# Prompt attention over a latent cache: V held in TensorE, probabilities scaled before they are turned

## The chip, the cores and the metric

The kernel runs on one core of a Trainium2 chip. It is one program: two layers of a model, for a prompt of 1024 tokens and for one new token of each of 8 sequences. The metric is the time of one execution on the device in microseconds (us), taken as a median of several runs. Engines are named as in the profile: PE is TensorE's matmul, PEld its weight load, DVE is VectorE, ACT is ScalarE, POOL is GpSimd, SP is SyncE. Everything is float32.

## The reference, cut to what matters

Only the prompt's attention in the first layer is touched. There are 8 heads, 1024 query positions in 8 blocks of 128, and keys of 64 + 32 numbers (a part of each head from the latent row, and a rotated part that all heads share). The reference works in the latent space; the kernel multiplies the latent rows out into keys and values per head, which is the same result:

```
s = q_lat . c_kv + q_pe . k_pe            # = q_nope . (w_uk c_kv) + q_pe . k_pe
s = s * (64 + 32) ** -0.5
s = where(k_pos <= q_pos, s, -inf)
p = softmax(s)
mla_out[h] = (p . c_kv) . w_uv[h]         # = p . (c_kv w_uv[h]),  64 numbers per head and position
out = concat(mla_out, gla_out) @ w_out
```

The softmax divides by the sum of a row. It makes no difference to the result whether the probabilities are divided by it or the finished output.

## The kernel before, in words

The program is written engine by engine; each engine carries out its own list in order, and waits on semaphores. There is no planner: the order of the lists is the order of the code. The stage in question is `pe_mla`, `act_mla` and `dve_mla`. An engine enters it when all three have left the stage before (phase 8), and the decode attention over cached pages (`pe_pages` and the others) begins when all three have left it (phase 9). Only the first two page gathers of that decode, which POOL issues, are allowed to start with this stage.

A unit is one head with one query block i. It needs the key blocks 0 to i, so it is 128 x (i+1) wide: from 128 to 1024. `MU` lists the 64 units, head by head, and within a head in the order of `QORDER`: 0, 7, 1, 6, 2, 5, 3, 4. For each unit u:

- `scores` (PE, L1304): the query block is stationary, 96 x 128, and the keys KH move, in pieces of at most 512 columns, into one of two pairs of PSUM banks (0-1 or 2-3).
- `mask` (DVE, L1397): one instruction adds the causal mask, writes the sum to SBUF as SP_ and gives the maximum of each row; a small one (L1400) makes the negative scaled maximum.
- `soft` (ACT, L1368): the exponential in place, with the sum of each row.
- `turn` (PE, L1316): i+1 transposes of 128 x 128 into PSUM banks 4-5, of which there is one set.
- `finish` (DVE): the inverse of the row sums (L1409), then the copy of the turned blocks to SBUF as PT (L1414).
- `values` (PE, L1328): the turned probabilities are stationary, 128 x 128, and 64 columns of V move; i+1 matmuls add up in bank 6 or 7.
- `output` (ACT, L1364): the result, scaled by the inverse, goes to O, positions in partitions.

Each float32 matmul of scores, values and keys is recorded as two passes, each with its weight load; a transpose is one.

`keys` makes the 64 x 1024 keys of a head (PE, L1289, four matmuls into banks 4-5; DVE copies them, L1387). KH has two buffers, so the keys of head h+2 are made after the last unit of head h. SP_, the maxima and the sums have two buffers, PT one.

The lists of the loop before are, for unit u: PE scores(u+1), turn(u), values(u-1); ACT exponential of u, output(u-2); DVE mask(u+1), inverse(u), copy(u). After the last unit PE turns O into the layout that the projection needs, in 32 transposes (L1352), and DVE copies them to MO (L1427).

Of the kernel before, what the change touches and what calls it, by code (L numbers as in the profile page):

```python
# [23 lines left out]
P = 128  # L24
D, SEQ, DEC = 1024, 1024, 8
T = SEQ + DEC
# [39 lines left out]
def build(nc, io):  # L66
    ctx = ExitStack()
    with ctx:
# [7 lines left out]
        def sem(name):  # L76
            return ctx.enter_context(nc.semaphore(name))

        def at(off, *dims):
            n = int(np.prod(dims))  # L80
            v = arena[:, off:off + n]
            if len(dims) == 2:
                v = v.rearrange("p (a b) -> p a b", a=dims[0])
            elif len(dims) == 3:
                v = v.rearrange("p (a b c) -> p a b c", a=dims[0], b=dims[1])
            return v
# [1110 lines left out]
                ins = dve.tensor_scalar(dst, src, GK ** -0.5, None, ALU.mult)  # L1197
            ins.then_inc(gs_o, 1)

        KVROW = [at(A_TMP + NH * T + q * KVD, KVD) for q in range(2)]  # L1200
        r_ps, r_cp, d_ps = (sem(x) for x in ("r_ps", "r_cp", "d_ps"))
        row_out = [sem("row_out0"), sem("row_out1")]
# [47 lines left out]


        V = at(A_GV, NT + 1, 512)
        o = A_TMP + NH * T
        KH = [at(o + q * SEQ, SEQ) for q in range(2)]; o += 2 * SEQ
        assert o <= A_END
        SP_ = [at(A_PB + T_CQ * T + q * SEQ, SEQ) for q in range(2)]
        PT = at(A_PB + T_CQ * T + 2 * SEQ, SEQ)
        O = at(A_PB + T_GQ * T, NT, 512)
        o = A_CONST + CONST_SIZE - 64
        m_max, m_neg, m_sum, m_inv = (at(o + 2 * q, 2) for q in range(4))  # L1260
        v_ps, v_cp, kh_ps, kh_cp, kh_pe = (sem(x) for x in ("v_ps", "v_cp", "kh_ps", "kh_cp", "kh_pe"))
        m_s, m_mask, m_p, m_t, m_tc, m_o, m_oc = (
            sem(x) for x in ("m_s", "m_mask", "m_p", "m_t", "m_tc", "m_o", "m_oc"))

        QORDER = [i for q in range(NT // 2) for i in (q, NT - 1 - q)]
        MU = [(h, i) for h in range(NH) for i in QORDER]

        def pe_mla_values(pe, units):
            for tt in units:
# [9 lines left out]
                dve.wait_ge(v_ps, tt + 1)  # L1279
                dve.tensor_copy(V[:, tt, :], ps[:, 6 + tt % 2, :]).then_inc(v_cp, 1)  # L1280

        def pe_mla(pe):
            def keys(h):

                if h >= 2:
                    pe.wait_ge(m_tc, NT * (h - 1))
                for c in range(2):
                    for k in range(2):
                        mm = pe.matmul(ps[0:64, 4 + c, :], w_uk[:, k, h * 64:h * 64 + 64],  # L1289
                                       PB[:, T_CKV + k, c * 512:(c + 1) * 512], start=(k == 0), stop=(k == 1))  # L1290
                mm.then_inc(kh_ps, 1)

            def scores(u):
                h, i = MU[u]
                if u % NT == 0:
                    pe.wait_ge(kh_cp, h + 1)
                if h < 2 and u % NT == 0:
                    pe.wait_ge(kh_pe, 2)
                if u >= 2:
                    pe.wait_ge(m_mask, u - 1)  # L1300
                nk = (i + 1) * P
                for c in range(0, nk, 512):
                    w = min(512, nk - c)
                    mm = pe.matmul(ps[:, 2 * (u % 2) + c // 512, 0:w], QH[0:96, h, i * P:(i + 1) * P],  # L1304
                                   KH[h % 2][0:96, c:c + w], start=True, stop=True)
                mm.then_inc(m_s, 1)

            def turn(u):
                h, i = MU[u]
                pe.wait_ge(m_p, u + 1)  # L1310
                if u % NT == 0:
                    pe.wait_ge(kh_cp, h + 2 if h + 1 < NH else h + 1)
                if u:
                    pe.wait_ge(m_tc, u)
                for j in range(i + 1):
                    mm = pe.transpose(ps[:, 4 + j // 4, (j % 4) * P:(j % 4) * P + P], SP_[u % 2][:, j * P:(j + 1) * P],  # L1316
                                      ident[:, :])
                mm.then_inc(m_t, 1)

            def values(u):  # L1320
                h, i = MU[u]
                pe.wait_ge(m_tc, u + 1)
                if u == 0:
                    pe.wait_ge(v_cp, NT)
                if u >= 2:
                    pe.wait_ge(m_oc, u - 1)
                for j in range(i + 1):
                    mm = pe.matmul(ps[:, 6 + u % 2, 0:64], PT[:, j * P:(j + 1) * P], V[:, j, h * 64:h * 64 + 64],  # L1328
                                   start=(j == 0), stop=(j == i))
                mm.then_inc(m_o, 1)  # L1330

            keys(0)
            for u, (h, i) in enumerate(MU):
                if u == 0:
                    scores(0)
                    pe.wait_ge(kh_cp, 1)
                    keys(1)
                if u + 1 < len(MU):
                    scores(u + 1)
                turn(u)  # L1340
                if u:
                    values(u - 1)
                if u % NT == NT - 1 and h + 2 < NH:
                    keys(h + 2)
            values(len(MU) - 1)
            pe.wait_ge(m_oc, len(MU))

            for tt in range(NT):
                if tt >= 4:
                    pe.wait_ge(mo_c, tt - 3)  # L1350
                for f in range(4):
                    mm = pe.transpose(ps[:, tt % 4, f * P:(f + 1) * P], O[:, tt, f * P:(f + 1) * P], ident[:, :])  # L1352
                mm.then_inc(mo_t, 1)
            leave("pe", pe)

        mo_t, mo_c = sem("mo_t"), sem("mo_c")
        MO = at(A_END - 4 * T, 4, T)

        def act_mla(act):
            def output(u):  # L1360
                h, i = MU[u]
                act.wait_ge(m_o, u + 1)
                act.wait_ge(m_iv, u + 1)
                act.mul(O[:, i, h * 64:h * 64 + 64], ps[:, 6 + u % 2, 0:64], m_inv[:, u % 2:u % 2 + 1]).then_inc(m_oc, 1)  # L1364

            for u, (h, i) in enumerate(MU):
                act.wait_ge(m_ng, u + 1)
                act.activation(SP_[u % 2][:, 0:(i + 1) * P], SP_[u % 2][:, 0:(i + 1) * P], ACT.Exp,  # L1368
                               bias=m_neg[:, u % 2:u % 2 + 1], scale=MLA_SCALE,
                               accum_out=m_sum[:, u % 2:u % 2 + 1]).then_inc(m_p, 1)  # L1370
                if u >= 2:
                    output(u - 2)
            output(len(MU) - 2)
            output(len(MU) - 1)
            act.wait_ge(m_oc, len(MU))
            leave("act", act)

        m_ng, m_iv = sem("m_ng"), sem("m_iv")
# [1 line left out]
        def dve_mla(dve):  # L1380
            for q in range(2):
                dve.wait_ge(row_out[q], 16 * (NT // 2))
            for q in range(2):
                dve.tensor_copy(KH[q][64:96, :], PB[64:96, T_MISC, 0:SEQ]).then_inc(kh_pe, 1)
            def keys(h):
                dve.wait_ge(kh_ps, h + 1)
                dve.tensor_copy(KH[h % 2][0:64, :].rearrange("p (c t) -> p c t", c=2), ps[0:64, 4:6, :]).then_inc(kh_cp, 1)  # L1387

            def mask(u):
                h, i = MU[u]  # L1390
                nk = (i + 1) * P
                dve.wait_ge(m_s, u + 1)
                if u >= 2:
                    dve.wait_ge(m_t, u - 1)
                    dve.wait_ge(m_p, u - 1)
                pv = ps[:, 2 * (u % 2):2 * (u % 2) + 2, :].rearrange("p a b -> p (a b)")[:, 0:nk]
                dve.tensor_tensor_reduce(SP_[u % 2][:, 0:nk], pv, causal[:, SEQ - nk:SEQ], 1.0, NEG, ALU.add, ALU.max,  # L1397
                                         m_max[:, u % 2:u % 2 + 1]).then_inc(m_mask, 1)
                dve.wait_ge(m_mask, u + 1)
                dve.tensor_scalar(m_neg[:, u % 2:u % 2 + 1], m_max[:, u % 2:u % 2 + 1], -MLA_SCALE, None,  # L1400
                                  ALU.mult).then_inc(m_ng, 1)

            def finish(u):
                h, i = MU[u]
                nk = (i + 1) * P
                dve.wait_ge(m_p, u + 1)
                if u >= 2:
                    dve.wait_ge(m_oc, u - 1)
                dve.reciprocal(m_inv[:, u % 2:u % 2 + 1], m_sum[:, u % 2:u % 2 + 1]).then_inc(m_iv, 1)  # L1409
                dve.wait_ge(m_t, u + 1)  # L1410
                if u >= 1:
                    dve.wait_ge(m_o, u)
                pv = ps[:, 4:6, :].rearrange("p a b -> p (a b)")[:, 0:nk]
                dve.tensor_copy(PT[:, 0:nk], pv).then_inc(m_tc, 1)  # L1414

            keys(0)
            mask(0)
            keys(1)
            for u, (h, i) in enumerate(MU):
                if u + 1 < len(MU):  # L1420
                    mask(u + 1)
                finish(u)
                if u % NT == NT - 1 and h + 2 < NH:
                    keys(h + 2)
            for tt in range(NT):
                dve.wait_ge(mo_t, tt + 1)
                dve.tensor_copy(MO[:, :, tt * P:(tt + 1) * P], ps[:, tt % 4, :].rearrange("p (f t) -> p f t", f=4)).then_inc(mo_c, 1)  # L1427
            dve.wait_ge(mo_c, NT)
            leave("dve", dve)


        NGRP = DEC * NG
        GW = GP * KVD
        QW = GW // 4
        KV = [at(o, GP, KVD) for o in (A_TMP, A_RING, A_TOP, A_TOP + GW)]
        o = A_TOP + 2 * GW
# [1418 lines left out]
```

## Time and profile before

| | us |
|---|---|
| median of 3 runs | 3666.47 (3664.84 to 3669.62) |
| the profiled execution, its own time | 3665.12 |
| its span, first to last instruction | 3663.2 |
| mean granted clock of TensorE over the span | 0.965 |

The rows come from one execution that the hardware profiler recorded. Its span is 1.9 us shorter than its own time. A page gives busy time per engine over the whole span; a table by windows gives it for a stretch, with the granted clock (1.0 is 2.4 GHz, and the chip grants either that or half of it, so 0.96 is a mean over time). Matmuls overlap each other and their ends are modelled, so rates are read from the distance of starts, not from their lengths.

### The profile page before, as it was taken

How to read it: one execution, taken by the hardware profiler on the slowest of the kernel's cores; microseconds unless marked ns; L12 is line 12 of the kernel's file. 1: busy time of each engine (PE TensorE's matmuls, PEld its weight loads, DVE VectorE, ACT ScalarE, POOL GpSimd, SP SyncE). 2: the span in 40 equal slices, each digit the busy share in tenths (PEclk: the TensorE clock that was granted, in tenths of full speed). 3: DMA queues.
4: the chain of work that ended last, by engine and by line, in shares of the span. 5: the costliest groups of instructions: out<-in, count | busy, mean ns of one | idle time of the engine just before them, and what ended most of it. 6: DMA issues, size and time to landing. Idle time of an engine off the chain costs nothing. (4 is left out here: it accounts for less than half of the span.)

```text
span 3663.2 us, 44774 instructions
## 1 busy us (share of the span) xinstructions
PE 3403.8 (93%) x18200; PEld 2498.2 (68%) x18200; DVE 1722.7 (47%) x3701; ACT 630.1 (17%) x1628; POOL 62.8 (2%) x90
## 2 busy tenths in 40 slices
PE   9999889767989999999989999999877999999997
PEld 5675556545558777776877867767653777777676
DVE  0216455687254333457751223224565433335777
ACT  1214233233120000000120111112223000000002
POOL 0000000011000000000000000000000000000000
PEclk9999799899999999999999999999987999999998
DMA  3120100397321111011221111212210111111122
GB/s 133 35 58 1 62 17 1 141 352 300 124 69 47 46 46 46 34 60 64 95 81 41 63 53 51 91 37 83 92 35 23 46 46 42 39 46 60 64 85 103
DMA packets 63528, 266.55 MB, mean 73 GB/s; under 512 B 6288, under 2 KB 24728, under 8 KB 52352
## 3 DMA queue, kind: packets, MB, share of 16 engines
q1 hardware_dynamic: 55072, 176.94, 14.0%
q0 software_dynamic: 8288, 87.30, 6.3%
q8 instruction: 114, 1.87, 0.2%
q14 instruction: 54, 0.44, 0.0%
HBM read 246.29 MB, written 17.93 MB: 72 GB/s over the span
## 5 line engine op out<-in xcount | busy, mean ns | idle before, releaser
L512 PE MATMUL ps<-arena 128*128 128x344 f32 (+1 forms) x4928 | 1081.2, 383 | 13.8 <-ACT arena L553 12.0
L512 PEld LDWEIGHTS ps<-arena 128*128 128x128 f32 x4928 | 831.7, 191 | 264.5 <-issue 23.2
L759 PE MATMUL ps<-arena 128*128 128x344 f32 (+1 forms) x2464 | 539.5, 381 | 1.5 <-DVE arena L678 1.5
L759 PEld LDWEIGHTS ps<-arena 128*128 128x128 f32 x2464 | 414.6, 190 | 127.2 <-DVE arena L678 3.4
L1937 PE MATMUL ps<-arena 128*128 128x344 f32 x1152 | 352.8, 463 | 15.5 <-ACT arena L352 5.7
L1937 PEld LDWEIGHTS ps<-arena 128*128 128x128 f32 x1152 | 219.7, 194 | 134.5 <-issue 24.5
L216 PE MATMUL ps<-arena 128*128 128x344 f32 x672 | 198.7, 459 | 8.7 <-DMA arena<-in_w_a 8.7
L1948 PE MATMUL ps<-arena 128*128 128x256 f32 (+1 forms) x864 | 206.3, 395 | 0.0
L1948 PEld LDWEIGHTS ps<-arena 128*128 128x128 f32 (+1 forms) x864 | 178.8, 263 | 23.4 <-issue 6.0
L555 ACT ACTIVATE arena<-arena 128x688 f32<-128x688 f32 (+1 forms) x88 | 55.7, 633 | 756.4 <-DVE arena L617 756.4
L216 PEld LDWEIGHTS ps<-arena 128*128 128x128 f32 x672 | 129.5, 193 | 77.2 <-DMA arena<-in_w_a 8.7
L1649 DVE STREAM_TRANSPOSE arena<-arena 128x1152 f32<-128x1152 f32 x128 | 167.4, 1351 | 19.9 <-DMA arena<-in_cache,arena 19.9
L2076 ACT ACTIVATE arena<-arena 128x128 f32<-128x128 f32 (+1 forms) x192 | 84.0, 439 | 275.5 <-DVE arena L2120 275.5
L1523 PE MATMUL ps<-arena 128*32 128x128 f32 x2304 | 79.1, 298 | 55.8 <-DVE arena L1649 55.8
L374 PE MATMUL ps<-arena 128*128 128x344 f32 x384 | 113.6, 458 | 0.8 <-DVEq L155 0.8
L2112 DVE TENSOR_TENSOR arena<-ps,arena 128x256 f32<-128x256 f32 (+1 forms) x96 | 48.0, 542 | 139.1 <-PE ps L2034 91.3
L1523 PEld LDWEIGHTS ps<-arena 128*32 128x32 f32 x2304 | 69.1, 120 | 64.7 <-DVE arena L1649 63.5
L591 DVE TENSOR_TENSOR arena<-arena 128x512 f32<-128x512 f32 x44 | 30.4, 691 | 153.1 <-DMA arena<-in_w_fi 153.1
L374 PEld LDWEIGHTS ps<-arena 128*128 128x128 f32 x384 | 73.8, 192 | 39.5 <-issue 1.5
L1988 DVE COPY arena<-ps 128x344 f32<-128x344 f32 x36 | 18.5, 516 | 172.6 <-PE ps L1937 172.5
L614 DVE TENSOR_TENSOR arena<-arena,ps 128x344 f32<-128x344 f32 (+1 forms) x88 | 37.2, 423 | 109.0 <-PE ps L512 109.0
L617 DVE TENSOR_TENSOR arena<-arena,ps 128x344 f32<-128x344 f32 (+1 forms) x88 | 37.2, 423 | 108.9 <-PE ps L512 108.9
(321 smaller groups left out, 3670.5 us busy)
## 6 DMA issues: line engine op xcount, KB each, us to landing
arena<-in_w_fi SPq DMA_DIRECT2D x44, 1024.0 KB, 4.8
arena<-in_w_fo SPq DMA_DIRECT2D x16, 1536.0 KB, 6.3
arena<-in_w_fo SPq DMA_DIRECT2D x16, 1280.0 KB, 5.6
arena<-in_w_out_a SPq DMA_DIRECT2D x24, 512.0 KB, 3.5
arena<-in_w_qk SPq DMA_DIRECT2D x24, 512.0 KB, 3.5
arena<-in_c SPq DMA_DIRECT2D x6, 2048.0 KB, 11.7
arena<-in_x SPq DMA_DIRECT2D x6, 1376.0 KB, 10.1
arena<-in_w_a SPq DMA_DIRECT2D x14, 512.0 KB, 3.5
```

What stands on the lines that cost most here:

```text
L216: mm = pe.matmul(ps[:, 3 * u + c, 0:C], w[:, k, :], X[:, k, chunk(c)], start=(k == 0), stop=(k == KD - 1))
L374: mm = pe.matmul(ps[:, 3 * u + s // 2 % 3, 0:C], w[:, k, :], rhs(k)[:, chunk(c)], start=(k == 0), stop=(k == kt - 1))
L512: mm = pe.matmul(ps[:, BANK[p], 0:HALF[s]], prod[j][p][0], prod[j][p][1], start=(j == 0), stop=(j == 3))
L555: act.activation(GATE[:, 0:2 * HALF[s]], GATE[:, 0:2 * HALF[s]], ACT.Silu).then_inc(st_g, 1)
L614: dve.tensor_tensor(v, u, bank["p7"], ALU.add).then_inc(st_e, 1)
L759: mm = pe.matmul(ps[:, BANK[p], 0:HALF[s]], prod[p][0], prod[p][1], start=(j == 0), stop=(j == NKP - 1))
L1523: mm = pe.matmul(ps[32 * j:32 * j + 32, n % 2, 0:P], QBD[n // NG % 2][:, cb, :], KVT[(4 * n + j) % 8][:, :, cb * 32:cb * 32 + 32], start=( ...
L1649: dve.transpose(KVT[(4 * n + q) % 8], KV[n % 4][:, 4 * q:4 * q + 4, :]).then_inc(kt_done, 1)
L1937: mm = pe.matmul(ps[:, b, 0:C], w[:, k, :], X[:, k, chunk(c)], start=(k == 0), stop=(k == KD - 1))
L1948: mm = pe.matmul(ps[0:P if tt < NT else DEC, b, 0:256], X[:, k, block_slice(g, tt)], w[:, k, :], start=(k == 0), stop=(k == KD - 1))
L2076: act.activation(DS[n % 2][:, j, 0:nk], DS[n % 2][:, j, 0:nk], ACT.Exp, bias=DMX[:, n % 2, j:j + 1], scale=DIL_SCALE, accum_out=s[:, 260 + ...
L2112: dve.tensor_tensor(DS[n % 2][:, a::2, 0:nk], ps[:, a, :].rearrange("p (b k) -> p b k", k=2 * P)[:, :, 0:nk], BIAS[i % 2][:, a::2, 2 * P - ...
```

## The change

Four things change in the stage, together.

- Values: V becomes stationary (128 x 64, one head), and the turned probabilities move (128 columns). Two heads with the same block are worked as a pair, the one into PSUM partitions 0-63, the other into 64-127. The result is already in the layout of MO, so the closing transposes of O and their copies are left out.
- The probabilities are multiplied by the inverse sums in SBUF by ACT (`norm`), before the turn; the output is then a plain copy, once per pair.
- `MU` runs over pairs of heads: both heads of a pair for each block of `QORDER`. KH and SP_ get four buffers, PT two. Keys of the next pair are made after units 5 and 11 of 16.
- The lists become, for unit u: PE turn(u), scores(u+2), after every second unit values of the pair, at times keys; ACT scaling(u+1), exponential(u+2), for odd u the output of the pair before; DVE inverse(u+1), mask(u+2), copy(u), at times keys.

The diff, cut to its core:

```diff
-        MU = [(h, i) for h in range(NH) for i in QORDER]
+        MU = [(h, i) for hp in range(0, NH, 2) for i in QORDER for h in (hp, hp + 1)]
+        KEYS_AT = {5: 0, 11: 1}
...
             def turn(u):
                 h, i = MU[u]
-                pe.wait_ge(m_p, u + 1)
-                if u % NT == 0:
-                    pe.wait_ge(kh_cp, h + 2 if h + 1 < NH else h + 1)
+                pe.wait_ge(m_n, u + 1)
+                pe.wait_ge(kh_cp, made[0])
                 if u:
                     pe.wait_ge(m_tc, u)
...
+            def values(w):
+                h, i = MU[2 * w]
+                pe.wait_ge(m_tc, 2 * w + 2)
...
+                for j in range(i + 1):
+                    for q in range(2):
+                        mm = pe.matmul(ps[64 * q:64 * q + 64, 6 + w % 2, 0:P], V[:, j, (h + q) * 64:(h + q) * 64 + 64],
+                                       PT[q][:, j * P:(j + 1) * P], start=(j == 0), stop=(j == i))
+                mm.then_inc(m_o, 1)
+
+            keys(0)
+            pe.wait_ge(kh_cp, 1)
+            keys(1)
+            scores(0)
+            scores(1)
+            for u, (h, i) in enumerate(MU):
+                turn(u)
+                if u + 2 < len(MU):
+                    scores(u + 2)
+                if u % 2:
+                    values(u // 2)
+                if u % 16 in KEYS_AT and h + 2 < NH:
+                    keys(h - h % 2 + 2 + KEYS_AT[u % 16])
...
-            for tt in range(NT):
-                if tt >= 4:
-                    pe.wait_ge(mo_c, tt - 3)
-                for f in range(4):
-                    mm = pe.transpose(ps[:, tt % 4, f * P:(f + 1) * P], O[:, tt, f * P:(f + 1) * P], ident[:, :])
-                mm.then_inc(mo_t, 1)
...
+            def norm(u):
+                h, i = MU[u]
+                act.wait_ge(m_iv, u + 1)
+                act.mul(SP_[u % 4][:, 0:(i + 1) * P], SP_[u % 4][:, 0:(i + 1) * P], m_inv[:, u % 4:u % 4 + 1]).then_inc(m_n, 1)
...
+            soft(0)
+            soft(1)
+            norm(0)
+            for u in range(len(MU)):
                 if u + 1 < len(MU):
+                    norm(u + 1)
+                if u + 2 < len(MU):
+                    soft(u + 2)
+                if u % 2 and u > 1:
+                    output(u // 2 - 1)
...
+            def inverse(u):
+                dve.wait_ge(m_p, u + 1)
+                dve.reciprocal(m_inv[:, u % 4:u % 4 + 1], m_sum[:, u % 4:u % 4 + 1]).then_inc(m_iv, 1)
 
             def finish(u):
...
                 dve.wait_ge(m_t, u + 1)
-                if u >= 1:
-                    dve.wait_ge(m_o, u)
+                if u >= 2:
+                    dve.wait_ge(m_o, u // 2)
...
-                dve.tensor_copy(PT[:, 0:nk], pv).then_inc(m_tc, 1)
+                dve.tensor_copy(PT[u % 2][:, 0:nk], pv).then_inc(m_tc, 1)
...
             for u, (h, i) in enumerate(MU):
                 if u + 1 < len(MU):
-                    mask(u + 1)
+                    inverse(u + 1)
+                if u + 2 < len(MU):
+                    mask(u + 2)
                 finish(u)
```

`made` counts the heads whose keys PE has issued, so every turn waits until DVE has copied them out of the banks that it shares with them.

## Rows read from the trace of the kernel before

**Rows 1.** The page: the span, and busy time, share and instructions of each engine.
```profile
span 3663.2 us, 44774 instructions
PE 3403.8 (93%) x18200; PEld 2498.2 (68%) x18200; DVE 1722.7 (47%) x3701; ACT 630.1 (17%) x1628; POOL 62.8 (2%) x90
```
**Rows 2.** Windows: us, PE, PEld, DVE, ACT, POOL busy, clock, DMA share, GB/s.
```profile
446.80:684.90 238.10, 210.92 (x1152) 141.73 (x1152) 127.66 (x338) 70.38 (x192) 2.53 (x2) 0.96 0.05 21
680.00:720.00 40.00, 24.81 (x475) 20.12 (x477) 30.29 (x39) 8.70 (x37) 3.75 (x4) 0.74 0.58 225
720.00:900.00 180.00, 125.19 (x2840) 91.14 (x2829) 147.60 (x159) 68.38 (x293) 24.36 (x26) 0.97 0.90 346
```
**Rows 3.** The stage by line: form and count, busy us, mean ns, idle before, releaser.
```profile
L1304 PE MATMUL ps<-arena 96*128 96x512 f32 (+3 forms) x192 | 79.0, 522 | 1.3 <-DVE arena L1387 1.3
L1328 PE MATMUL ps<-arena 128*128 128x64 f32 x576 | 72.1, 271 | 1.0 <-DVE arena L1414 1.0
L1368 ACT ACTIVATE arena<-arena 128x128 f32<-128x128 f32 (+3 forms) x64 | 49.5, 773 | 144.9 <-DVE arena L1400 144.9
L1414 DVE COPY arena<-ps 128x128 f32<-128x128 f32 (+3 forms) x64 | 48.5, 757 | 49.7 <-PE ps L1328 49.6
```
**Rows 4.** The stage by line, shapes apart: masks, copies and exponentials, narrowest and widest.
```profile
L1397 DVE CUSTOM_DVE_ANT_0 arena<-ps,arena 128x128 f32<-128x128 f32 x8 | 2.3, 282 | 0.6 <-PE ps L1304 0.6
L1397 DVE CUSTOM_DVE_ANT_0 arena<-ps,arena 128x1024 f32<-128x1024 f32 x8 | 9.8, 1225 | 5.8 <-PE ps L1304 5.8
L1414 DVE COPY arena<-ps 128x128 f32<-128x128 f32 x8 | 2.3, 289 | 0.0
L1414 DVE COPY arena<-ps 128x1024 f32<-128x1024 f32 x8 | 9.8, 1224 | 9.8 <-PE ps L1328 9.8
L1368 ACT ACTIVATE arena<-arena 128x128 f32<-128x128 f32 x8 | 3.2, 401 | 14.4 <-DVE arena L1400 14.4
L1368 ACT ACTIVATE arena<-arena 128x1024 f32<-128x1024 f32 x8 | 9.2, 1148 | 58.2 <-DVE arena L1400 58.2
```
**Rows 5.** Timeline of one unit: start us, us, engine, line, operation, count [idle before].
```profile
474.15 0.59 PE L1304 MATMUL ps<-arena 96*128 96x512 f32 x1
474.64 0.85 PE L1316 MATMUL ps<-arena 128*128 128x128 f32 x6
474.78 0.69 DVE L1397 CUSTOM_DVE_ANT_0 arena<-ps,arena 128x512 f32<-128x512 f32 x1 [0.29 <-PE ps L1304]
475.32 0.78 PE L1328 MATMUL ps<-arena 128*128 128x64 f32 x6
475.59 0.16 DVE L1409 RECIPROCAL arena<-arena 128x1 f32<-128x1 f32 x1
475.94 1.30 PE L1304 MATMUL ps<-arena 96*128 96x512 f32 x4
476.21 0.96 DVE L1414 COPY arena<-ps 128x768 f32<-128x768 f32 x1 [0.45 <-PE ps L1328]
477.31 0.63 PE L1316 MATMUL ps<-arena 128*128 128x128 f32 x4
```
**Rows 6.** Timeline: keys of head 1, the scores behind them, and DVE's copy.
```profile
453.62 3.65 PE L1289 MATMUL ps<-arena 128*64 128x512 f32 x8
457.20 1.98 PE L1304 MATMUL ps<-arena 96*128 96x512 f32 x4
457.31 1.22 DVE L1387 COPY arena<-ps 64x1024 f32<-64x1024 f32 x1 [3.09 <-PE ps L1289]
```
**Rows 7.** Timeline of the decode: matmuls into four column groups of 32.
```profile
840.11 2.17 PE L1523 MATMUL ps<-arena 128*32 128x128 f32 x72 [1.61 <-DVE arena L1649]
842.10 1.91 PE L1541 MATMUL ps<-arena 128*32 128x256 f32 x32
```
**Rows 8.** Timeline of PE at the stage's end: closing transposes, then the decode's first.
```profile
679.17 3.89 PE L1352 MATMUL ps<-arena 128*128 128x128 f32 x32 [0.41 <-ACT arena L1364]
684.94 0.85 PE L1510 MATMUL ps<-arena 96*32 96x64 f32 x33 [1.88 <-DVEq L155]
```

More of the change, by code:

```diff
@@ L1198, in dve_gla_decode_out @@
             ins.then_inc(gs_o, 1)
+        GW = GP * KVD
         KVROW = [at(A_TMP + NH * T + q * KVD, KVD) for q in range(2)]
@@ L1252, in build @@
         V = at(A_GV, NT + 1, 512)
[L1253 to L1258, printed above, removed]
+        KH = [at(A_TMP + GW + q * SEQ, SEQ) for q in range(2)] + [at(A_RING + GW, SEQ), at(A_PB + T_GQ * T + 6 * SEQ, SEQ)]
+        SP_ = [at(A_PB + T_GQ * T + q * SEQ, SEQ) for q in range(4)]
+        PT = [at(A_PB + T_GQ * T + (4 + q) * SEQ, SEQ) for q in range(2)]
+        assert 7 * SEQ <= 7 * T and A_TMP + GW + 2 * SEQ <= A_END - 4 * T
         o = A_CONST + CONST_SIZE - 64
-        m_max, m_neg, m_sum, m_inv = (at(o + 2 * q, 2) for q in range(4))
+        m_max, m_neg, m_sum, m_inv = (at(o + 4 * q, 4) for q in range(4))
         v_ps, v_cp, kh_ps, kh_cp, kh_pe = (sem(x) for x in ("v_ps", "v_cp", "kh_ps", "kh_cp", "kh_pe"))
@@ L1280, in dve_mla_values @@
                 dve.tensor_copy(V[:, tt, :], ps[:, 6 + tt % 2, :]).then_inc(v_cp, 1)
+        KEYS_AT = {5: 0, 11: 1}
         def pe_mla(pe):
+            made = [0]
             def keys(h):
                 if h >= 2:
-                    pe.wait_ge(m_tc, NT * (h - 1))
+                    pe.wait_ge(m_tc, MU.index((h - 2 - h % 2, QORDER[0])) + (6, 12)[h % 2])
                 for c in range(2):
@@ L1291, in keys @@
                 mm.then_inc(kh_ps, 1)
+                made[0] += 1
             def scores(u):
                 h, i = MU[u]
-                if u % NT == 0:
+                if i == QORDER[0]:
                     pe.wait_ge(kh_cp, h + 1)
-                if h < 2 and u % NT == 0:
-                    pe.wait_ge(kh_pe, 2)
+                    pe.wait_ge(kh_pe, 4)
                 if u >= 2:
@@ L1304, in scores @@
                     mm = pe.matmul(ps[:, 2 * (u % 2) + c // 512, 0:w], QH[0:96, h, i * P:(i + 1) * P],
-                                   KH[h % 2][0:96, c:c + w], start=True, stop=True)
+                                   KH[h % 4][0:96, c:c + w], start=True, stop=True)
                 mm.then_inc(m_s, 1)
@@ L1309, in turn @@
                 h, i = MU[u]
-                pe.wait_ge(m_p, u + 1)
-                if u % NT == 0:
-                    pe.wait_ge(kh_cp, h + 2 if h + 1 < NH else h + 1)
+                pe.wait_ge(m_n, u + 1)
+                pe.wait_ge(kh_cp, made[0])
                 if u:
@@ L1315, in turn @@
                 for j in range(i + 1):
-                    mm = pe.transpose(ps[:, 4 + j // 4, (j % 4) * P:(j % 4) * P + P], SP_[u % 2][:, j * P:(j + 1) * P],
+                    mm = pe.transpose(ps[:, 4 + j // 4, (j % 4) * P:(j % 4) * P + P], SP_[u % 4][:, j * P:(j + 1) * P],
                                       ident[:, :])
                 mm.then_inc(m_t, 1)
[L1320 to L1323, printed above, removed]
+            def values(w):
+                h, i = MU[2 * w]
+                pe.wait_ge(m_tc, 2 * w + 2)
+                if w == 0:
@@ L1324, in values @@
                     pe.wait_ge(v_cp, NT)
-                if u >= 2:
-                    pe.wait_ge(m_oc, u - 1)
+                if w >= 2:
+                    pe.wait_ge(m_oc, w - 1)
                 for j in range(i + 1):
-                    mm = pe.matmul(ps[:, 6 + u % 2, 0:64], PT[:, j * P:(j + 1) * P], V[:, j, h * 64:h * 64 + 64],
-                                   start=(j == 0), stop=(j == i))
+                    for q in range(2):
+                        mm = pe.matmul(ps[64 * q:64 * q + 64, 6 + w % 2, 0:P], V[:, j, (h + q) * 64:(h + q) * 64 + 64],
+                                       PT[q][:, j * P:(j + 1) * P], start=(j == 0), stop=(j == i))
@@ L1330, in values @@
                 mm.then_inc(m_o, 1)
             keys(0)
+            pe.wait_ge(kh_cp, 1)
+            keys(1)
+            scores(0)
+            scores(1)
             for u, (h, i) in enumerate(MU):
[L1334 to L1339, printed above, removed]
-                turn(u)
[L1341 to L1344, printed above, removed]
@@ L1345, in pe_mla @@
-            values(len(MU) - 1)
-            pe.wait_ge(m_oc, len(MU))
-            for tt in range(NT):
-                if tt >= 4:
-                    pe.wait_ge(mo_c, tt - 3)
-                for f in range(4):
-                    mm = pe.transpose(ps[:, tt % 4, f * P:(f + 1) * P], O[:, tt, f * P:(f + 1) * P], ident[:, :])
-                mm.then_inc(mo_t, 1)
+                turn(u)
+                if u + 2 < len(MU):
+                    scores(u + 2)
+                if u % 2:
+                    values(u // 2)
@@ L1354, in pe_mla, with soft, output @@
+                if u % 16 in KEYS_AT and h + 2 < NH:
+                    keys(h - h % 2 + 2 + KEYS_AT[u % 16])
+            pe.wait_ge(m_oc, len(MU) // 2)
             leave("pe", pe)
-        mo_t, mo_c = sem("mo_t"), sem("mo_c")
+        m_n = sem("m_n")
         MO = at(A_END - 4 * T, 4, T)
         def act_mla(act):
-            def output(u):
+            def soft(u):
                 h, i = MU[u]
-                act.wait_ge(m_o, u + 1)
-                act.wait_ge(m_iv, u + 1)
[L1364 to L1375, printed above, removed]
+                act.wait_ge(m_ng, u + 1)
+                act.activation(SP_[u % 4][:, 0:(i + 1) * P], SP_[u % 4][:, 0:(i + 1) * P], ACT.Exp,
+                               bias=m_neg[:, u % 4:u % 4 + 1], scale=MLA_SCALE,
+                               accum_out=m_sum[:, u % 4:u % 4 + 1]).then_inc(m_p, 1)
+            def norm(u):
+                h, i = MU[u]
+                act.wait_ge(m_iv, u + 1)
+                act.mul(SP_[u % 4][:, 0:(i + 1) * P], SP_[u % 4][:, 0:(i + 1) * P], m_inv[:, u % 4:u % 4 + 1]).then_inc(m_n, 1)
+            def output(w):
+                h, i = MU[2 * w]
+                act.wait_ge(m_o, w + 1)
+                act.copy(MO[:, h // 2, i * P:(i + 1) * P], ps[:, 6 + w % 2, 0:P]).then_inc(m_oc, 1)
+            soft(0)
+            soft(1)
+            norm(0)
+            for u in range(len(MU)):
+                if u + 1 < len(MU):
+                    norm(u + 1)
[3 more added lines that the diff above has]
+                    output(u // 2 - 1)
+            output(len(MU) // 2 - 1)
+            act.wait_ge(m_oc, len(MU) // 2)
@@ L1382, in dve_mla @@
                 dve.wait_ge(row_out[q], 16 * (NT // 2))
-            for q in range(2):
+            for q in range(4):
                 dve.tensor_copy(KH[q][64:96, :], PB[64:96, T_MISC, 0:SEQ]).then_inc(kh_pe, 1)
@@ L1386, in keys @@
                 dve.wait_ge(kh_ps, h + 1)
-                dve.tensor_copy(KH[h % 2][0:64, :].rearrange("p (c t) -> p c t", c=2), ps[0:64, 4:6, :]).then_inc(kh_cp, 1)
+                dve.tensor_copy(KH[h % 4][0:64, :].rearrange("p (c t) -> p c t", c=2), ps[0:64, 4:6, :]).then_inc(kh_cp, 1)
             def mask(u):
@@ L1392, in mask @@
                 dve.wait_ge(m_s, u + 1)
-                if u >= 2:
-                    dve.wait_ge(m_t, u - 1)
-                    dve.wait_ge(m_p, u - 1)
+                if u >= 4:
+                    dve.wait_ge(m_t, u - 3)
+                    dve.wait_ge(m_n, u - 3)
                 pv = ps[:, 2 * (u % 2):2 * (u % 2) + 2, :].rearrange("p a b -> p (a b)")[:, 0:nk]
-                dve.tensor_tensor_reduce(SP_[u % 2][:, 0:nk], pv, causal[:, SEQ - nk:SEQ], 1.0, NEG, ALU.add, ALU.max,
-                                         m_max[:, u % 2:u % 2 + 1]).then_inc(m_mask, 1)
+                dve.tensor_tensor_reduce(SP_[u % 4][:, 0:nk], pv, causal[:, SEQ - nk:SEQ], 1.0, NEG, ALU.add, ALU.max,
+                                         m_max[:, u % 4:u % 4 + 1]).then_inc(m_mask, 1)
                 dve.wait_ge(m_mask, u + 1)
-                dve.tensor_scalar(m_neg[:, u % 2:u % 2 + 1], m_max[:, u % 2:u % 2 + 1], -MLA_SCALE, None,
+                dve.tensor_scalar(m_neg[:, u % 4:u % 4 + 1], m_max[:, u % 4:u % 4 + 1], -MLA_SCALE, None,
                                   ALU.mult).then_inc(m_ng, 1)
+            def inverse(u):
+                dve.wait_ge(m_p, u + 1)
+                dve.reciprocal(m_inv[:, u % 4:u % 4 + 1], m_sum[:, u % 4:u % 4 + 1]).then_inc(m_iv, 1)
             def finish(u):
@@ L1405, in finish @@
                 nk = (i + 1) * P
-                dve.wait_ge(m_p, u + 1)
+                dve.wait_ge(m_t, u + 1)
                 if u >= 2:
-                    dve.wait_ge(m_oc, u - 1)
-                dve.reciprocal(m_inv[:, u % 2:u % 2 + 1], m_sum[:, u % 2:u % 2 + 1]).then_inc(m_iv, 1)
-                dve.wait_ge(m_t, u + 1)
-                if u >= 1:
-                    dve.wait_ge(m_o, u)
+                    dve.wait_ge(m_o, u // 2)
                 pv = ps[:, 4:6, :].rearrange("p a b -> p (a b)")[:, 0:nk]
-                dve.tensor_copy(PT[:, 0:nk], pv).then_inc(m_tc, 1)
+                dve.tensor_copy(PT[u % 2][:, 0:nk], pv).then_inc(m_tc, 1)
             keys(0)
+            keys(1)
             mask(0)
-            keys(1)
+            mask(1)
+            inverse(0)
             for u, (h, i) in enumerate(MU):
                 if u + 1 < len(MU):
-                    mask(u + 1)
+                    inverse(u + 1)
+                if u + 2 < len(MU):
+                    mask(u + 2)
                 finish(u)
[L1423 to L1428, printed above, removed]
+                if u % 16 in KEYS_AT and h + 2 < NH:
+                    keys(h - h % 2 + 2 + KEYS_AT[u % 16])
             leave("dve", dve)
         NGRP = DEC * NG
-        GW = GP * KVD
         QW = GW // 4
```

## The prediction

> **What bounds the kernel now.** The page says which engine carries the program: PE is busy 93% of a span of 3663.2 us, DVE 47%, ACT 17% [rows 1]. The chain of waits says nothing of the changed stage, since it lies in the last part of the program; so I cut the stage out with a window. It runs from PE's first keys at 446.80 to the decode's first matmul at 684.94: 238.1 us, PE busy 210.9, DVE 127.7, ACT 70.4, granted clock 0.96 [rows 2, 8]. The groups by line then say who waits: ACT's exponentials stood idle 144.9 us for DVE's mask, DVE's copies 49.7 us for PE's values, PE nearly never at its matmuls [rows 3]. So PE sets the pace here, and DVE works beside it. A reader should see in the timeline of one unit why: the mask of the next unit starts at 474.78, while PE turns and multiplies this one (474.64 to 475.94), and the copy runs at 476.21 while PE already computes the scores after next (475.94) [rows 5]. Everything below asks whether that overlap survives.
>
> **The change, part by part.** There are 8 heads by 8 query blocks, 64 units; a unit of block i has n = i+1 key blocks of 128, 288 in all. A matmul is two recorded passes (the values' 288 are 576, rows 3).
>
> *Values with V stationary.* Now: six passes from 475.32 to 475.94, 0.103 each, 576 of them 59.5 us [rows 5]. After: as many passes, each moving 128 columns into a 64-wide column group, the two heads in turn on two groups. No row shows two groups of 64; the decode's four groups of 32 with the same 128 columns do 72 passes from 840.11 to 842.10, 0.0276 each, so 0.111 a pass with four at once [rows 7]. Two at once make 0.055, or 31.8 us in all; not at once, 0.111 and 63.9. I take the first, because the row shows groups running together. The gain is 27.7 us.
>
> *The array's width changes.* Eight 64-wide passes of the keys last 3.65 to the end of the last, which alone takes 0.59 [rows 5, 6]: 0.437 a pass. Eight such make 3.50, and the 128-wide scores start 3.58 after the first [rows 6]: 0.08 at the change. Each of 32 pairs changes twice, once in a wait; I charge 0.1 each, 3.2 us. The Trainium skill speaks against this change here: "TensorEngine Tiling (Array Packing)", Key Properties, says that a change of mode, not just of tile, drains the engine. Charged at both ends it would be 6.4 us instead of 3.2; the 0.08 agrees that a change costs something.
>
> *The transposes of O and their copies go* (679.17 to 684.94, 5.8 us [rows 8]), since the outputs arrive already turned.
>
> *ACT.* 64 scalings are added, 64 outputs of 64 columns become 32 of 128. No row has the scaling; the nearest are the exponentials, 0.40 to 1.15 by width [rows 4], 49.5 us in all [rows 3]. I take that; 0 to 49.5 us of ACT time, in an engine that idles 145. Its chain (exponential 1.15, inverse 0.16, scaling 1.15, some 0.5 of hand-offs: 3.0 at the widest) must fit between a mask and the turn of the same unit. That gap holds, for two wide units after two narrow ones, copy 0.29, turn 0.9, scores 0.4, mask 0.4, copy 1.2 and some 0.9 of hand-offs and values: 4.1. It is hidden; without that cover its 49.5 us would stand in the line.
>
> *The order of PE and DVE.* This decides. PE's queue becomes turn(u), scores(u+2), for odd u values, turn(u+1). DVE's becomes inverse(u+1), mask(u+2), copy(u). The turn of u+1 waits for copy(u), because there is one PSUM buffer for turned blocks. Copy(u) stands on DVE behind mask(u+2). Mask(u+2) waits for scores(u+2), which stand on PE behind turn(u). So in each unit turn and scores run with DVE idle, then mask and copy with PE idle, and values come after the copy. Before, the scores went ahead of the turn and the mask ran beside turn and values. With n blocks in unit u and m in unit u+2:
> turn: 6 blocks from 474.64 to 475.32, 0.113 n [rows 5];
> scores: two passes of 0.437/4 a block, 0.218 m;
> last pass to mask: 474.15 to 474.78 less 0.437, 0.19 [rows 5];
> mask: 0.282 at one block, 1.225 at eight [rows 4], 0.135 m + 0.147;
> mask's end to the next DVE instruction: 475.59 - 474.78 - 0.69 = 0.12 [rows 5];
> copy: 0.289 to 1.224 [rows 4], 0.134 n + 0.155;
> copy to turn: 477.31 - 476.21 - 0.96 = 0.14 [rows 5].
> Sum 0.247 n + 0.353 m + 0.752, 3.45 us at the mean of 4.5. Over 64 units: 71.1 + 101.0 + 48.1, less 0.9 for the last two, which have no scores to come: 219.3 us.
>
> *Keys.* Six of eight stand inside the loop, between copy and turn: 453.62 to 457.31 is 3.69, DVE's copy 1.22, 0.14 to the turn [rows 6]: 5.05, 30.3 us.
>
> The loop is 219.3 + 31.8 + 3.2 + 30.3 = 284.6 us. Its start: keys of head 1 at 453.62 at the latest, 3.69, 1.22, a mask 0.40, two exponentials of 0.40 with 0.2 behind each, a scaling 0.40 [rows 4, 6]: 460.5; the scores that used to stand before those keys are gone, so 460.1. End 744.7, an output and the hand-over 0.5 (an estimate): 745.2 against 684.94, **+60.3 us** at full clock. DVE's two more rope copies hide under the first keys. No DMA is moved; the page gathers and weight loads that wait for the stage's end shift with it, so the rest moves as a block.
>
> *The clock.* PE's own work in the loop is 32.5 + 62.8 + 31.8 + 21.0 = 148 of 284.6 us, and at the lower level (1.2 GHz) it takes twice as long. With a share s of the time there, the loop takes 284.6 / (1 - 0.342 s). The stage had 0.96 with PE busy 89%; the decode, where PE also alternates with DVE, has 0.97 at 70% busy, and 0.74 where it starts, at 62% [rows 2]. This loop, at 52% and some drains, is not in the trace. 0.97 gives +6, 0.74 gives +62; I take 0.90 (s = 0.2), nearer to the steady decode, whose pattern it shares: +21.
>
> The profiled execution took 3665.1 us (span 3663.2), 1.3 under the median 3666.5. 3665.1 + 60.3 + 20.9 = **3746 us**, slower by 2.2%.
>
> **Rivals.**
> *The clock falls further.* For it: less PE work per microsecond than in any long row here, with gaps of 1.6 to 2.1 us in every unit (mask, copy and hand-offs). Against it: the decode's 0.97. At 0.74: 3787. The Trainium skill has a rule that would bring this about, "TensorE: Matmul & The Clock Gate", Part 4: PE-mode transpose: transposes do not hold the clock up as matmuls do. No run here separates them.
> *The column groups do not run together.* Values take 63.9 us; with the clock at 0.90 the loop is 316.7 / (1 - 0.2 x 0.363) = 341.5: 3782. For it: no row has two groups of 64. Against it: rows 7.
> *Faster: the engines overlap as before.* If mask(u+2) and copy(u) still run beside PE's work, the stage loses values 27.7 and the closing transposes 5.8: 3632. It holds if mask(u+2) can start before turn(u) has ended; it decides from the point where 0.94 us of the 3.45 per unit is overlapped (60.3 / 64), which is no change at full clock. For it: PE is the busy engine and gets less work. Against it: the order of both queues.
>
> **How the numbers follow.** Forecast 0.74, with its own range of 3710 (full clock, half of the 0.45 of hand-offs per unit hidden) to 3765 (clock 0.82); clock 0.13; groups 0.07; overlap 0.05; anything near no change 0.01. The range of 3710 to 3790 takes in the two slow rivals' points and leaves out the overlap and the tails. Within 0.2% (7 us) is what a measurement of this kernel cannot tell from no change. Faster 0.05, same 0.01, slower 0.94.
>
> **What would show it.** Right: the stage lasts about 300 us, PE busy under 65% of it; masks wait for scores, turns and values for copies, some 1.5 us each time; the 32 values passes of a wide pair start every 0.055; ACT is off the chain. Wrong: masks that start before the turn ends; turns that wait for ACT's scaling; values spaced 0.11; a stage clock under 0.8; a change outside the stage of more than a few microseconds.

## The result, and the profile after

Slower by 3.8%: 3806.16 us (3804.16 to 3812.15, 4 runs) against 3668.05 for the kernel before in the same runs, ratio 1.0378 (95% interval 1.036 to 1.0396). The forecast was 3746, range 3710 to 3790: the right sign, and too small a loss.

The page of the changed kernel, span, busy engines and the slices of PE's clock (40 equal slices, tenths of full speed):

```profile
span 3810.3 us, 44575 instructions
PE 3453.4 (91%) x18168; PEld 2508.4 (66%) x18168; DVE 1718.4 (45%) x3695; ACT 669.7 (18%) x1660; POOL 63.1 (2%) x90
PEclk9999667769999999999999999999978999999999
```

PE is busy 50 us longer than before [rows 1] with 32 instructions fewer. The clock has a hole of five slices, which is the changed stage. By windows (columns as in rows 2), the stage from the first keys to the decode's first matmul, then a steady part of the decode:

```profile
452.30:834.90 382.60, 256.40 (x1120) 150.02 (x1121) 123.10 (x333) 110.01 (x224) 2.85 (x2) 0.68 0.03 13
874.90:1054.90 180.00, 125.47 (x2848) 91.29 (x2838) 148.57 (x161) 68.33 (x293) 23.41 (x25) 0.97 0.88 338
```

The stage takes 382.6 us instead of 238.1, at a clock of 0.68 instead of 0.96 [rows 2]. That is 144.5 of the 147 us by which the two profiled executions differ (3812.15 and 3665.12); the stage also starts 5.5 us later in this execution, and what lies behind it is 2.9 us shorter. The steady decode is as before [rows 2]. By line:

```profile
L1307 PE MATMUL ps<-arena 96*128 96x512 f32 (+3 forms) x192 | 106.9, 681 | 0.9 <-DVE arena L1396 0.9
L1331 PE MATMUL ps<-arena 128*64 128x128 f32 x576 | 65.0, 403 | 54.9 <-DVE arena L1423 54.9
L1318 PE MATMUL ps<-arena 128*128 128x128 f32 x288 | 62.6, 363 | 68.5 <-DVE arena L1423 58.9 <-issue 8.1 <-ACT arena L1365 1.4
L1358 ACT ACTIVATE arena<-arena 128x128 f32<-128x128 f32 (+7 forms) x64 | 49.6, 775 | 209.6 <-DVE arena L1409 209.6
L1365 ACT ACTIVATE arena<-arena 128x128 f32<-128x128 f32 (+7 forms) x64 | 49.5, 775 | 56.1 <-DVE arena L1414 55.1
L1406 DVE CUSTOM_DVE_ANT_0 arena<-ps,arena 128x128 f32<-128x128 f32 (+7 forms) x64 | 48.5, 758 | 185.3 <-PE ps L1307 185.2
L1423 DVE COPY arena<-ps 128x128 f32<-128x128 f32 (+7 forms) x64 | 48.5, 758 | 5.1 <-PE ps L1318 4.3 <-issue 0.9
```

Compare the last column with [rows 3], and turns and masks with these two lines of the kernel before:

```profile
L1316 PE MATMUL ps<-arena 128*128 128x128 f32 x288 | 45.5, 287 | 16.7 <-ACT arena L1368 10.1 <-DVE arena L1414 6.0
L1397 DVE CUSTOM_DVE_ANT_0 arena<-ps,arena 128x128 f32<-128x128 f32 (+3 forms) x64 | 48.4, 757 | 17.4 <-PE ps L1304 16.6
```

Values (L1331) and turns (L1318) now wait 114 us for DVE's copies, the masks (L1406) 185 us for scores; before, turns waited 6.0 us for copies, masks 16.6 us for scores, and PE hardly waited at scores and values. The same 192 passes of scores last 106.9 us where they lasted 79.0: that is the clock. ACT's scalings (L1365, 49.5 us) hold up a turn for 1.4 us in all. The alternation is plain in two units of equal widths (4 blocks each, 5 in the unit two ahead), the first at full clock, the second at half:

```profile
733.01 0.63 PE L1318 MATMUL ps<-arena 128*128 128x128 f32 x4 [1.36 <-issue]
733.47 1.25 PE L1307 MATMUL ps<-arena 96*128 96x512 f32 x4
734.75 0.82 DVE L1406 CUSTOM_DVE_ANT_0 arena<-ps,arena 128x640 f32<-128x640 f32 x1 [1.78 <-PE ps L1307]
735.70 0.69 DVE L1423 COPY arena<-ps 128x512 f32<-128x512 f32 x1
736.54 1.09 PE L1318 MATMUL ps<-arena 128*128 128x128 f32 x4 [1.82 <-DVE arena L1423]
737.42 2.34 PE L1307 MATMUL ps<-arena 96*128 96x512 f32 x4
739.79 0.82 DVE L1406 CUSTOM_DVE_ANT_0 arena<-ps,arena 128x640 f32<-128x640 f32 x1 [2.87 <-PE ps L1307]
740.74 0.69 DVE L1423 COPY arena<-ps 128x512 f32<-128x512 f32 x1
741.49 0.48 PE L1331 MATMUL ps<-arena 128*64 128x128 f32 x2 [1.73 <-DVE arena L1423]
```

Turn, scores, mask, copy, and only then the next turn: 736.54 - 733.01 = 3.53 us, where the prediction's sum gives 0.247 x 4 + 0.353 x 5 + 0.752 = 3.51. The second unit takes 4.95 to the values behind it, since PE's own part takes twice as long; DVE's does not.

### The profile page after: what moved, and what is told of

Read it like the earlier page. It is cut to its first block and busy times, and to the rows that moved or that the text cites. A ratio compares the mean times of both kernels' runs of the same rounds, so it can differ in the third digit from the quotient of the medians.

```text
span 3810.3 us, 44575 instructions
## 1 busy us (share of the span) xinstructions
PE 3453.4 (91%) x18168; PEld 2508.4 (66%) x18168; DVE 1718.4 (45%) x3695; ACT 669.7 (18%) x1660; POOL 63.1 (2%) x90
## 5 line engine op out<-in xcount | busy, mean ns | idle before, releaser
L512 PEld LDWEIGHTS ps<-arena 128*128 128x128 f32 x4928 | 831.4, 191 | 264.2 <-issue 22.7
L759 PEld LDWEIGHTS ps<-arena 128*128 128x128 f32 x2464 | 414.6, 190 | 127.3 <-DVE arena L678 3.4
L1945 PEld LDWEIGHTS ps<-arena 128*128 128x128 f32 x1152 | 219.4, 193 | 134.1 <-issue 24.4
L216 PEld LDWEIGHTS ps<-arena 128*128 128x128 f32 x672 | 129.8, 193 | 78.3 <-DMA arena<-in_w_a 9.5
L1406 DVE CUSTOM_DVE_ANT_0 arena<-ps,arena 128x128 f32<-128x128 f32 (+7 forms) x64 | 48.5, 758 | 185.3 <-PE ps L1307 185.2
L1318 PE MATMUL ps<-arena 128*128 128x128 f32 x288 | 62.6, 363 | 68.5 <-DVE arena L1423 58.9
L1331 PE MATMUL ps<-arena 128*64 128x128 f32 x576 | 65.0, 403 | 54.9 <-DVE arena L1423 54.9
L1318 PEld LDWEIGHTS ps<-arena 128*128 128x128 f32 x288 | 43.1, 183 | 99.9 <-issue 98.3
L1307 PE MATMUL ps<-arena 96*128 96x512 f32 (+3 forms) x192 | 106.9, 681 | 0.9 <-DVE arena L1396 0.9
```

The costliest lines, as they stand in the source:

```text
L216: mm = pe.matmul(ps[:, 3 * u + c, 0:C], w[:, k, :], X[:, k, chunk(c)], start=(k == 0), stop=(k == KD - 1))
L512: mm = pe.matmul(ps[:, BANK[p], 0:HALF[s]], prod[j][p][0], prod[j][p][1], start=(j == 0), stop=(j == 3))
L759: mm = pe.matmul(ps[:, BANK[p], 0:HALF[s]], prod[p][0], prod[p][1], start=(j == 0), stop=(j == NKP - 1))
L1945: mm = pe.matmul(ps[:, b, 0:C], w[:, k, :], X[:, k, chunk(c)], start=(k == 0), stop=(k == KD - 1))
```

## Experiments

Each run was timed against the kernel before on the same chip; the chips differ between runs, and the kernel before took 3665.66 to 3668.05 us on them. Stage is from the first keys to the decode's first matmul.

| run | median us | kernel before | ratio (95%) | stage us | stage clock |
|---|---|---|---|---|---|
| the change | 3806.16 | 3668.05 | 1.0378 (1.0360-1.0396) | 382.6 | 0.68 |
| copies first on DVE | 3682.89 | 3665.66 | 1.0046 (1.0033-1.0059) | 252.5 | 0.89 |
| scores first on PE | 3694.42 | 3665.66 | 1.0076 (1.0057-1.0096) | 264.8 | 0.89 |
| filling with matmuls | 3729.75 | 3665.66 | 1.0167 (1.0149-1.0186) | 302.3 | 0.98 |
| filling with transposes | 3731.95 | 3665.66 | 1.0174 (1.0154-1.0194) | 302.2 | 0.98 |
| half the filling | 3730.51 | 3667.06 | 1.0174 (1.0157-1.0191) | 302.9 | 0.98 |
| before, turn first | 3806.42 | 3667.06 | 1.0373 (1.0353-1.0393) | 388.1 | 0.69 |
| before, turn first, half filling | 3733.25 | 3667.69 | 1.0179 (1.0162-1.0196) | 305.1 | 0.97 |
| three units ahead | 3638.51 | 3667.06 | 0.9919 (0.9903-0.9936) | 211.2 | 0.98 |
| three ahead, values late | 3623.17 | 3667.06 | 0.9875 (0.9859-0.9892) | 201.4 | 0.98 |

**Copies first on DVE.** The one line of the order that the prediction blamed:

```diff
-    inverse(u + 1); mask(u + 2); finish(u)
+    finish(u); inverse(u + 1); mask(u + 2)
```

> The changed kernel with one thing moved: DVE copies the turned blocks of unit u before it inverts u+1 and masks u+2 (before: inverse, mask, copy). Same instructions, same counts. Theory A (the order makes PE and DVE alternate, and the idle PE then loses its clock): copies run beside the scores, masks beside values and the next turn; what is left is the chain inverse, scaling, turn, copy of some 3.0 us a unit. Stage about 240 us instead of 383, clock 0.9 or more, program 3660 to 3700. Theory B (V stationary in 64-wide groups, with its changes of array width, is itself slow and is what lowers the clock): the order does not matter much, stage clock stays under 0.8, program 3750 to 3810. Theory C (ACT's added scaling stands in the chain): no gain or a small one, 3780 to 3810.

3682.89, 123 us less than the change with the same instructions. The window of the stage, and two groups by line:

```profile
447.50:700.00 252.50, 192.80 (x1120) 115.50 (x1120) 121.68 (x333) 108.24 (x224) 2.85 (x2) 0.89 0.05 19
L1318 PE MATMUL ps<-arena 128*128 128x128 f32 x288 | 49.3, 303 | 49.2 <-ACT arena L1365 40.8 <-issue 8.1
L1331 PE MATMUL ps<-arena 128*64 128x128 f32 x576 | 48.8, 328 | 7.7 <-DVE arena L1423 7.6
```

The values' wait for copies is down from 54.9 to 7.6 us. The turns now wait for ACT's scaling (40.8 instead of 1.4): the chain that was hidden is the next bound, as expected. Theories B and C fall. The stage is somewhat longer than the expected 240 us, its clock just under the expected 0.9, and the program is still 0.5% slower than the kernel before.

**Scores first on PE.** The same knot, untied at the other end:

```diff
-    turn(u); scores(u + 2)
+    scores(u + 2); turn(u)
```

> The changed kernel with one thing moved on PE: scores(u+2) ahead of turn(u) (before: behind it). DVE's order stays inverse, mask, copy. Theory A: the mask runs beside the turn and, every second unit, beside the scores; PE still waits for mask and copy ahead of the values. Some 3.1 us a unit: stage 240 to 255, clock 0.9 or more, program 3665 to 3710. Theory B: clock under 0.8, 3750 to 3810. Theory C: 3780 to 3810.

3694.42, 112 us less than the change; two groups of its stage by line:

```profile
L1406 DVE CUSTOM_DVE_ANT_0 arena<-ps,arena 128x128 f32<-128x128 f32 (+7 forms) x64 | 48.2, 753 | 62.8 <-PE ps L1307 62.7
L1331 PE MATMUL ps<-arena 128*64 128x128 f32 x576 | 48.4, 326 | 49.2 <-DVE arena L1423 49.2
```

The masks' wait for scores falls from 185.2 to 62.7 us; the values still wait for copies, 49.2 us, as expected. The program lies in the range expected, the stage (264.8) above 240 to 255 and the clock (0.89) just under 0.9. So either end unties most of the knot: what costs most is that both calls stand as they do.

**Filling.** The order of the change is kept, and PE gets useless work in its gaps:

```diff
     turn(u); scores(u + 2)
+    if u >= 4: pe.wait_ge(m_oc, u // 2 - 1)
+    for _ in range(2):
+        pe.matmul(ps[:, 6 + u // 2 % 2, P:512], QH[0:96, h, 0:P], KH[h % 4][0:96, 0:384], start=True, stop=True)
```

> The changed kernel with more work for PE: behind the scores of each unit two matmuls of 384 columns (four passes, some 1.3 us at full clock) whose result nobody reads, in the time in which PE waits for mask and copy (1.6 to 2.1 us a unit). The order is untouched. Theory A: nothing in the chain gets longer at full clock, and the clock rises to 0.95 or more, since PE is no longer idle half of the time: loop about 285 to 300 us instead of 369, program 3730 to 3755, so faster by 50 to 75 us with 84 us more of PE work. If the low clock has another cause (theory B), the program is as slow or slower: 3806 to 3900.

3729.75: 76 us faster than the change, with 256 recorded passes more. The stage, and the masks in it, which still wait for scores, so that the engines still alternate:

```profile
447.30:749.60 302.30, 258.61 (x1376) 146.82 (x1377) 123.13 (x333) 109.90 (x224) 2.85 (x2) 0.98 0.04 16
L1410 DVE CUSTOM_DVE_ANT_0 arena<-ps,arena 128x128 f32<-128x128 f32 (+7 forms) x64 | 48.5, 758 | 116.6 <-PE ps L1307 112.2 <-ACT arena L1369 4.3
```

With transposes in place of the matmuls (12 of `pe.transpose(ps[:, 6 + u // 2 % 2, ...], V[:, f % 8, 0:P], ident)` a unit):

> As the run with filling matmuls, but the filling is 12 transposes of 128 x 128 per unit (12 x 0.11 = 1.3 us at full clock). If transposes count for the clock as matmuls do: the same 3730 to 3755, stage clock 0.95 or more. If they do not (a rule of the Trainium skill, TensorE: Matmul & The Clock Gate, Part 4): the clock stays near 0.68, at half level the filling is longer than the gap, program 3806 to 3900.

```profile
448.10:750.30 302.20, 259.75 (x1889) 187.09 (x1891) 123.14 (x333) 109.91 (x224) 2.85 (x2) 0.98 0.04 17
```

The same clock and the same time, so in this stage transposes kept the clock as matmuls did. The Trainium skill, "TensorE: Matmul & The Clock Gate", Part 4, says that they do not count in the same way; this run, with float32 transposes among matmuls, does not bear it out. With one matmul in place of two:

> The changed kernel with half the filling (one matmul, two passes of 384 columns, 0.65 us a unit at full clock). If the clock falls by the share of time in which PE is idle: stage clock between 0.68 and 0.98, 0.85 to 0.97, program 3735 to 3775. If any filling between the units is enough: 3730 as with the full filling.

```profile
447.90:750.80 302.90, 219.17 (x1248) 122.65 (x1248) 122.99 (x333) 109.87 (x224) 2.85 (x2) 0.98 0.04 16
475.00:750.00 275.00, 196.63 (x1199) 114.02 (x1198) 112.73 (x306) 103.23 (x211) 0.00 (x0) 1.00 0.00 1
```

Half is as good as the whole, 3730.51: the second of the two expectations came out, not the proportion. PE is busy 67% of the stage in the change, 72% here and 86% with the whole filling, at clocks of 0.68, 0.98 and 0.98; from 475 on this stage has full clock throughout.

**The kernel before, with the turn first.** V still moves, no scaling in SBUF, heads one by one:

```diff
-    scores(u + 1); turn(u); values(u - 1)
+    turn(u); scores(u + 1); values(u - 1)
```

> The kernel before with one thing moved on PE: turn(u) ahead of scores(u+1) (before: behind them). V stays the moving operand, no scaling in SBUF, no pairs. Theory A (order alone): turn 0.51, scores 0.98, hand-off 0.19, mask 0.90, copy 0.76 with 0.2 before and 0.14 behind stand in one line, 3.5 to 3.6 us a unit instead of 3.0; values run beside the mask. Stage 265 to 280 us instead of 238, clock 0.85 to 0.95 (PE is busy about 70%), program 3690 to 3725. Theory B (the loss belongs to V stationary and its column groups): no change, 3660 to 3675.

```profile
447.90:836.00 388.10, 296.63 (x1152) 212.09 (x1152) 127.73 (x338) 70.90 (x192) 2.52 (x2) 0.69 0.03 13
```

3806.42, with a stage of 388.1 us. The sign was expected and the size missed (3690 to 3725, stage 265 to 280), and by the same term: 0.85 to 0.95 was forecast for the clock, 0.69 was granted. So I filled this one too:

```diff
     values(u - 1)
+    if u >= 2: pe.wait_ge(m_oc, u - 1)
+    pe.matmul(ps[:, 6 + u % 2, P:512], QH[0:96, h, 0:P], KH[h % 2][0:96, 0:384], start=True, stop=True)
```

> The kernel before with turn(u) ahead of scores(u+1), as in the run that came out at 3806 with a stage clock of 0.69, and besides half the filling (one matmul, two passes of 384 columns a unit, read by nobody) behind the values. Theory A (order, and the clock as its consequence): the chain at full clock is turn, scores, hand-off 0.19, mask, then the longer of copy and exponential: 242 us over 64 units, keys 30, start 14, closing transposes 6, so a stage of 290 to 300 us, clock 0.95 or more, program 3715 to 3735. If in this older form the low clock or the loss has another cause: 3800 or more.

```profile
449.30:754.40 305.10, 254.53 (x1280) 162.40 (x1280) 126.53 (x338) 68.64 (x192) 2.53 (x2) 0.97 0.04 16
```

3733.25, within the range expected; the stage, 305.1 us, is somewhat above 290 to 300. In the old form and in the new one the program stands some 65 us over the kernel before at nearly full clock (65.6 and 64.1), and the clock costs some 75 more (73 and 76). So a loss of this size comes without V stationary, and does not need it. The two 65s are not made of the same parts: the new form's contains what the change saves.

**Three units ahead.** Copies first, and everything before the turn one unit earlier; four buffers of SP_ are enough for it:

```diff
 PE   turn(u); scores(u + 3); values if u is odd
 ACT  norm(u + 2); soft(u + 3)
 DVE  finish(u); inverse(u + 2); mask(u + 3)
```

> The changed kernel with copies ahead of inverse and mask on DVE, and scores, masks, exponentials and scalings one unit further ahead (scores(u+3), inverse and scaling(u+2)). In the run with copies first, what was left was the chain mask, exponential, inverse, scaling, turn (turns waited 97 us for the scaling). One unit more of lead takes it off: PE's own 2.1 us a unit and the six keys at 5 us are left, with values that wait for a copy. Stage 190 to 210 us, clock 0.93 or more, program 3615 to 3640: faster than before. If instead something else holds it (ACT's 110 us, array width), 3660 to 3690 as with copies first.

```profile
447.20:658.40 211.20, 172.24 (x1120) 101.35 (x1120) 123.11 (x333) 108.29 (x224) 2.85 (x2) 0.98 0.06 23
```

3638.51, in the range expected, with a stage just above 190 to 210 us: faster than the kernel before by 0.8%. (The 97 us in the expectation add the 40.8 us that PE's matmuls waited and the 56.2 us that its weight loads waited, in good part at the same time.) Then the values of a pair one unit later, and the scores ahead of the turn:

```diff
+    scores(u + 3)
+    if u % 2 == 0 and u: values(u // 2 - 1)
     turn(u)
```

> As the run three units ahead, with scores(u+3) in front of turn(u), and the values of a pair one unit later, so that they no longer stand behind the copy of their own second head; the scores also cover DVE's copy of new keys. Another 0.3 to 0.5 us a unit: stage 175 to 200 us, program 3600 to 3630. If DVE sets the pace by then (mask, inverse, copy some 2.0 us a unit), equal to the run three units ahead within 5 us.

```profile
447.10:648.50 201.40, 178.40 (x1120) 101.88 (x1121) 120.23 (x333) 108.34 (x224) 2.85 (x2) 0.98 0.06 24
```

3623.17, again in the range, with a stage just above 175 to 200: 1.25% under the kernel before, the version to keep. It is 15 us under the run before it, so the rival in which DVE sets the pace falls. PE is busy 178.4 us in its stage instead of 210.9. How much of the 44 us belongs to V stationary and how much to the longer lead was not separated.

## Why the prediction was wrong in size, and where it was right

*The order of PE and DVE: right.* With what the change saves taken off, it was worked out at +60.3 us at full clock. With the filling, which holds the clock at 0.98 and leaves the order, the program stands 64.1 us over the kernel before. One unit measured 3.53 where the sum has 3.51. The two runs that move one call each take away 123 and 112 of the 138 us, so this order is the cause of most of the loss, by the waits and by the clock that comes with them.

*Values with V stationary: right.* At full clock in the changed kernel, 24 passes from the first to the keys behind them:

```profile
726.70 1.53 PE L1331 MATMUL ps<-arena 128*64 128x128 f32 x24 [1.86 <-DVE arena L1423]
728.06 3.60 PE L1292 MATMUL ps<-arena 128*64 128x512 f32 x8
```

1.36 us, 0.057 a pass, against 0.055 worked out and 0.103 before [rows 5]: two groups of 64 do run together, and that rival falls.

*ACT: right.* The scalings took 49.5 us and held up turns for 1.4.

*The clock: the step that failed.* I took 0.90, "nearer to the steady decode, whose pattern it shares", and gave the lower rival 0.74. Granted were 0.68. The term of +20.9 us came out as 76 (the change against its filled copy). A stage clock under 0.8 stood among the prediction's own signs of being wrong. The formula itself held: with a share of 0.64 at the lower level, 284.6 / (1 - 0.342 x 0.64) is 364 us; measured from the first turn at 465.5 to the last output at 834.4, 369. Three things were wrong in choosing its argument. The row with 0.74 was a stretch of 40 us with one idle time of 5.98 us in it; it was taken for a bound, and nothing made it one:

```profile
692.83 3.46 PE L1523 MATMUL ps<-arena 128*32 128x128 f32 x72 [5.98 <-DVE arena L1649]
```

And the loop does not share the steady decode's pattern: there PE works some 3.9 us after a wait of 1.61 [rows 7], here 1.7 us (733.01 to 734.72) between waits of 1.4 and 1.8. Busy shares, last, were used as a scale between rows. In the changed kernel, two stretches of the same stage:

```profile
523.50:540.50 17.00, 11.45 (x44) 6.36 (x44) 5.45 (x15) 5.55 (x11) 0.00 (x0) 0.50 0.00 1
625.80:639.50 13.70, 9.21 (x60) 4.77 (x60) 4.38 (x13) 4.62 (x10) 0.00 (x0) 1.00 0.01 2
```

PE is busy 67% of both. In the first it runs at half clock and spends those 67% on less work; it stayed there for the whole 17 us, with turns and scores between waits of 1.7 to 2 us for copies. So a low clock lengthens PE's work and makes the busy share look healthy. The 0.68 is a mean of the two levels: in windows of 1 us the changed stage goes from one to the other more than 40 times, with up to 26 us at half (467 to 493) and up to 23 at full (620 to 643). The filling runs show that PE's waits bring this about. What in the pattern of work and waits decides the level at a given moment stays open. The rival in which the clock falls further was the true course, with its price too low; the transposes that it names are not the reason, since as filling they raised the clock as matmuls did.

*The faster rival* (the engines overlap as before) was false for this order. Moving one call was not enough to make it true (3682.89 and 3694.42, both slower than before): it took the longer lead as well, which gave 3638.51 and 3623.17 against the 3632 of that rival.

## What to carry to other kernels

Before an order is changed, write the two queues side by side and ask which call of each must have ended before the other can go on; a look-ahead of two units is worth little if its scores stand behind the turn and its mask ahead of the copy. Where such an order lets PE idle in every unit, price the fall to half clock by its whole possible depth and not by the nearest stretch of the trace: here it cost 73 to 76 us, more than the some 65 us by which the program with this order stands over the kernel before at nearly full clock. A run with useless work in the gaps tells the two apart.

## What the runs showed of the hardware that was not expected

More work for PE made the program faster: one matmul per unit that nobody reads, some 0.65 us by the distance of its passes, raised the stage's clock from 0.68 to 0.98 and took 76 us off; a second one changed nothing (3730.51 and 3729.75). Transposes did the same as matmuls (3731.95). And the busy share does not tell the level: 17 us were granted 0.50 with PE busy 67%, in the same stage in which 13.7 us with the same share were granted 1.00.
